# Long convolutions: four value and gate units split for TensorE, low halves by GpSimd, and one more tap of eight tiles moved off VectorE

### What is the reference?

```python
def conformer_conv_mixer(h, w_in, conv_w, conv_b, ln_g, ln_b, w_out):
    proj = h @ w_in                                   # (256, 1024) @ (1024, 6144)
    val, glu_gate, z = jnp.split(proj, 3, axis=-1)    # 2048 channels each
    u = val * jax.nn.sigmoid(glu_gate)
    u = causal_depthwise_conv(u, conv_w) + conv_b     # 31 taps, each channel by itself
    u = jax.nn.silu(layer_norm(u, ln_g, ln_b))
    return (u * jax.nn.silu(z)) @ w_out
...
for i in range(DEPTH):                                # i = 0 and 3 are this mixer
    hn = rms_norm(x, a_norm[j])
    x = x + conformer_conv_mixer(hn, a_w_in[j], ...)
```

### What does the change do?

Units of tiles 5, 8, 10 and 13 of both mixers are split, with both low halves made by GpSimd between its taps four tiles earlier, and the high halves by ScalarE two sigmoids ahead. Before them, inside tiles 0 and 1, ScalarE and GpSimd write `xh` and `xl` from the normed input. Tiles 3, 4, 6, 7, 9, 11, 12 and 14 give 12 taps instead of 11 to ScalarE and GpSimd, and 19 to VectorE.

```diff
+VG_SPLIT = (5, 8, 10, 13)
+ONE_MORE = (3, 4, 6, 7, 9, 11, 12, 14)
...
-                n["vg"].append((group((u_done, j * KE + c + 1)), unit_in(w, [(c * P, P), (E + c * P, P)], True, plain=(ph == 0 or c > 0))))
+                n["vg"].append((group((u_done, j * KE + c + 1)), unit_in(w, [(c * P, P), (E + c * P, P)], c == 0, plain=(c not in VG_SPLIT and (ph == 0 or c > 0)))))
...
-        RESPLIT = (1, 2, 4, 5)
+        RESPLIT = (0, 1, 2, 3, 4, 5)
...
+            elif ph == 3:
+                group_done(act, u)
+            elif ph == 0:
+                pass
...
-        def norm_low(dve, ph, g):
+        def norm_low(dve, ph, g, engine=nc.vector):
...
+        def taps_pool(c):
+            return TAPS_POOL + (c in ONE_MORE)
+
+        def taps_ahead(j, c):
+            return sum(taps_pool(i % KE) for i in range(j * KE + c))
...
                 nc.scalar.activation(csg[:, c % 2, :], bank[g % 2][:, S:2 * S], ACT.Sigmoid).then_inc(sg_done, 1)
+                if c + 2 < KE:
+                    hi_to(act, last(n["vg"][c + 2][1]))
+                if 1 <= c < 3:
+                    for r in (2 * c - 2, 2 * c - 1):
+                        norm_high(act, n["ph"], r, n["vg"][0][1])
...
-                for i in range(TAPS_POOL):
+                for i in range(taps_pool(c)):
...
-                    k = TAPS_DVE + i
-                    m = (j * KE + c) * TAPS_POOL + i
+                    k = TAPS - taps_pool(c) + i
+                    m = taps_ahead(j, c) + i
...
-                first = (j * KE + c) * TAPS_POOL
-                for i in range(2, TAPS_POOL):
-                    if i == TAPS_POOL // 2 and c + 1 < KE:
-                        lo_pool_to(pool, ahead(n["vg"][c + 1][1]))
+                first = taps_ahead(j, c)
+                for i in range(2, taps_pool(c)):
+                    if i in (6, 9) and 2 <= c < KE - 4:
+                        lo_pool_to(pool, hs(n["vg"][5 if c == 2 else c + 4][1])[0 if i == 6 else 1])
...
+                if c < 2:
+                    for r in (2 * c, 2 * c + 1):
+                        norm_low(pool, n["ph"], r, nc.gpsimd)
...
+                    left_out = k >= TAPS - taps_pool(c)
...
+                    if left_out:
+                        continue
...
-                    proj_T(pe, *n["vg"][c], c == j, n["ph"], between=between_halves if (j, c) == (0, 0) else None)
+                    proj_T(pe, *n["vg"][c], c in (j, VG_SPLIT[0]), n["ph"], between=between_halves if (j, c) == (0, 0) else None)
```

More of the change, by code:

```diff
@@ L718, in norm_high @@
             nc.scalar.copy(xh[:, 2 * g:2 * g + 2, :], sqb[:, 2 * g:2 * g + 2, :]).then_inc(xh_done, 1)
-        def norm_low(dve, ph, g):
+        def norm_low(dve, ph, g, engine=nc.vector):
             dve.wait_ge(xh_done, 4 * RESPLIT.index(ph) + g + 1)
-            nc.vector.tensor_tensor(xl[:, 2 * g:2 * g + 2, :], sqb[:, 2 * g:2 * g + 2, :],
+            engine.tensor_tensor(xl[:, 2 * g:2 * g + 2, :], sqb[:, 2 * g:2 * g + 2, :],
                                     xh[:, 2 * g:2 * g + 2, :].bitcast(F32), ALU.subtract).then_inc(xn_done, 1)
@@ L1034, in sigmoid @@
                 g, u = n["vg"][c]
-                act_ahead(act, u)
                 if j == 1 and c == 0:
+                    act_ahead(act, u)
                     raw_wait(act, n["ph"], 0)
@@ L1133, in conf_pool @@
                         .then_inc(tap_done, 3 if i == 3 else 1)
-                pool.wait_ge(tap_done, first + TAPS_POOL)
+                pool.wait_ge(tap_done, first + taps_pool(c))
                 nc.gpsimd.tensor_tensor(accp[:, c % 2, 0, :], accp[:, c % 2, 0, :], accp[:, c % 2, 1, :], ALU.add).then_inc(pool_sum, 1)
+                if c < 2:
+                    for r in (2 * c, 2 * c + 1):
+                        norm_low(pool, n["ph"], r, nc.gpsimd)
             for c in range(KE):
@@ L1162, in gated @@
                 if c >= 4:
-                    wait(dve, tmp_done, (j * KE + c - 3) * TAPS_POOL)
+                    wait(dve, tmp_done, taps_ahead(j, c - 3))
                 nc.vector.tensor_tensor(up[:, c % 4, TAPS - 1:UPW], bank[g % 2][:, 0:S], csg[:, c % 2, :],
@@ L1817, in qk_half @@
                     if G == 1 and b == 0:
-                        pe.wait_ge(xn_done, k // 2 + 1)
+                        pe.wait_ge(xn_done, 4 * RESPLIT.index(n["ph"]) + k // 2 + 1)
                     for r in range(2):
```

### What does the profiler show before the change?

The page is one execution under the profiler, slowest core; times in us unless marked ns, Lnnn a source line. Parts: engine busy times, 40 slices in busy tenths (PEclk is TensorE's granted clock), DMA queues, the critical chain, the costliest instruction groups (busy, mean ns, idle before and its releaser), DMA issues.

```text
span 1454.4 us, 25118 instructions
## 1 busy us (share of the span) xinstructions
PE 1437.9 (99%) x9287; PEld 1284.8 (88%) x9287; DVE 1061.1 (73%) x2236; ACT 848.2 (58%) x1618; POOL 466.5 (32%) x445
## 2 busy tenths in 40 slices
PE   9999999999999999999999999999999999999999
PEld 7888899998889998888998888998997779988887
DVE  5899766555787698888499997665547778786632
ACT  4567666545566455555455677544547766565542
POOL 2777622433233300000046885105652102000043
PEclk9999999999999999999999999999999999999999
DMA  7554464666654568876645544665673234576653
GB/s 209 152 156 146 144 203 149 226 188 149 143 137 149 167 171 217 208 201 186 189 118 145 146 145 144 190 170 174 167 210 117 88 103 142 163 203 174 193 194 106
DMA packets 308109, 239.40 MB, mean 165 GB/s; under 512 B 18017, under 2 KB 286707, under 8 KB 307988
## 3 DMA queue, kind: packets, MB, share of 16 engines
q1 hardware_dynamic: 295816, 228.70, 54.1%
q10 hardware_dynamic: 12172, 9.10, 2.7%
HBM read 236.02 MB, written 1.75 MB: 163 GB/s over the span
## 4 chain that ended last, share of the span: by engine, by line
PE 67%; DVE 22%; issue 5%; ACT 4%; POOL 2%; DMA 1%; DVEq 0%; POOLq 0%; SPq 0%; ACTq 0%
PE bank L821 12%; DVE bank L1224 11%; PE bank L823 6%; PE bank L896 3%; PE bank L898 3%; PE bank L897 3%; PE bank L1804 3%; DVE wlo L381 3%; PE bank L1805 3%; PE bank L1806 3%; PE bank L2164 3%; PE bank L799 3%; PE bank L803 1%; PE bank L2166 1%; PE bank L918 1%
## 5 line engine op out<-in xcount | busy, mean ns | idle before, releaser
L381 POOL TENSOR_TENSOR wlo<-ring,whi 128x1024 fp32r<-128x1024 f32 x87 | 219.0, 2524 | 832.5 <-ACT whi L372 832.4
L372 ACT CAST whi<-ring 128x1024 fp32r<-128x1024 f32 x336 | 344.9, 1046 | 187.5 <-PE bank L1806 46.3
L381 DVE TENSOR_TENSOR wlo<-ring,whi 128x1024 fp32r<-128x1024 f32 (+1 forms) x249 | 306.7, 1252 | 144.7 <-ACT whi L372 144.0
L799 PE MATMUL bank<-sqb,ring 128*128 128x256 f32 x1504 | 331.8, 380 | 1.0 <-DVE sqb L667 0.8
L799 PEld LDWEIGHTS bank<-sqb,ring 128*128 128x128 f32 x1504 | 283.7, 190 | 47.6 <-issue 7.6
L821 PE MATMUL bank<-xhl,whi 128*128 128x512 f32 x768 | 268.0, 395 | 1.4 <-DVE xhl L722 1.4
L1224 DVE SCALAR_TENSOR_TENSOR bank<-scratch,convw,bank 128x256 f32<-128x256 f32 x600 | 240.4, 480 | 0.0
L1132 POOL TENSOR_TENSOR scratch<-scratch 128x256 f32<-128x256 f32 x288 | 199.6, 731 | 98.8 <-ACT scratch L1074 75.1
L823 PE MATMUL bank<-xhl,wlo 128*128 128x256 f32 x768 | 213.4, 278 | 0.0
L821 PEld LDWEIGHTS bank<-xhl,whi 128*128 128x128 f32 x768 | 144.0, 188 | 35.4 <-issue 2.1
L1074 ACT ACTIVATE scratch<-scratch,convw 128x256 f32<-128x256 f32 x320 | 146.3, 500 | 48.0 <-POOL scratch L1132 47.1
(11 more groups left out here) (364 smaller groups left out, 2712.1 us busy)
## 6 DMA issues: line engine op xcount, KB each, us to landing
ring<-in_a_w_in_dram SPq DMA_DIRECT2D x64, 512.0 KB, 5.2
ring<-in_b_w_in_dram SPq DMA_DIRECT2D x32, 1024.0 KB, 6.1
ring<-in_c_w_in_dram SPq DMA_DIRECT2D x64, 512.0 KB, 5.0
ring<-in_w_in_dram SPq DMA_DIRECT2D x26, 1024.0 KB, 5.3
ring<-in_w_ffn_in_dram SPq DMA_DIRECT2D x44, 512.0 KB, 5.0
ring<-in_a_w_in_dram SPq DMA_DIRECT2D x16, 1024.0 KB, 5.1
ring<-in_a_w_out_dram SPq DMA_DIRECT2D x16, 1024.0 KB, 5.4
ring<-in_w_ffn_out_dram SPq DMA_DIRECT2D x10, 1024.0 KB, 4.9
```

The lines of the kernel that those rows point to most:

```text
L372: nc.scalar.copy(piece(whi, h)[:, :, 0:n], src).then_inc(hi_done, 1)
L381: engine.tensor_tensor(piece(wlo, h)[:, :, 0:n], src, piece(whi, h)[:, :, 0:n].bitcast(F32), ALU.subtract).then_inc(done, 1)
L799: mm = nc.tensor.matmul(o, halves[h][1][:, k, :], sqb[:, k, :], start=(k == 0), stop=(k == KD - 1))
```

### How fast was the old version?

| | |
|---|---|
| median of 3 runs | 1458.75 us (1455.9 to 1460.18) |
| profiled execution, its own time | 1456.15 us |
| its span | 1454.4 us |
| TensorE busy | 1437.9 us (99%) |
| VectorE busy | 1061.1 us (73%) |
| ScalarE busy | 848.2 us (58%) |
| GpSimd busy | 466.5 us (32%) |

### Did it help?

Change in run time: +2.3%.

The changed kernel takes 1492.26 us (median of 4, 1490.55 to 1493.85), the kernel before 1457.33 us in the same comparison: ratio 1.0232, 95% interval 1.0217 to 1.0247. The forecast was 1464 us, range 1450 to 1474: the direction held, the size did not, and the time lies 18 us above the range.

A forecast was written before the change was run, and what follows sets the result against it. VectorE, TensorE and GpSimd were taken as nearly level, with GpSimd's low halves lengthening pairs of tiles: about 6 us later a convolution, cut by slack to 2 to 3, 5 us in both; predicted 1464 us, range 1450 to 1474.

The forecast's parts named there:

- what each piece costs: Per long convolution: GpSimd pays 5.6 us for eight taps and 20.2 us for eight low halves; VectorE loses 3.1 us.
- TensorE's gain: Split instead of plain passes save TensorE 1.4 us a unit, 5.5 us a convolution, lost again waiting inside the sixth z unit.
- the term for a pair of tiles with low halves in it: Pairs with tiles 4, 6 and 9: GpSimd needs 20.3, 19.6 and 19.6 us, so each costs 2.4 to 3.1 us more.
- slack at tile 3: Tile 3 begins with some slack, so 2 to 3 us are lost a convolution instead of about 6.
- the light ones: The three light pairs of tiles in a convolution give back 0.5 us each.

### Why the direction was right and the size wrong

**The main cause.** The change cost 34.9 us (1457.33 to 1492.26), and the greater part of it, 23.4 us, goes back to the 16 low halves that GpSimd makes (2.4 us each, 19.0 us in the first convolution). They stand in the middle of its additions of taps, inside tiles 2, 4, 6 and 9 (those for tile 5 three tiles ahead, the others four), and GpSimd's sums and ScalarE's sigmoids pace VectorE and TensorE there. With TensorE's units plain, but high and low halves made all the same, the kernel took 1487.48 us; with those low halves cut to an eighth, 0.46 us each, 1464.05 us. Each low half was shortened by 1.9 us, 30.6 us in all, and 23.4 us came off the time: three quarters of what was taken from GpSimd came off the end. With the high halves cut to an eighth instead, and the low halves whole, it took 1483.91 us, 3.6 us less.

**Right: what each piece costs, but for one left out.** The forecast had 20.2 us of low halves and 5.6 us of taps a convolution for GpSimd; the trace has 19.0 us and 6.0 us (105.9 for 99.9). The forecast left out GpSimd's four low parts of the input, 5.0 us a convolution; they lie in tiles 0 and 1, where GpSimd waited before. With them, the taps, the high halves and short low halves left in, the kernel lost only 4.8 us (1464.05 for 1459.25).

**Right that TensorE's gain is worth nothing, wrong on where it goes.** The forecast had 5.5 us a convolution gained and lost again in a wait for the last tile's sums inside the sixth z unit. The kernel that makes all the halves but multiplies plainly took 1487.48 us, against 1492.26 with the split products: TensorE's shorter work bought nothing. But that wait did not grow: TensorE waited there 0.5 us, and 0.6 before. In the first convolution it waited inside the tiles, 8.2 us for low halves and 5.8 us for gates (0.2 before).

**Wrong: the term for a pair of tiles with low halves in it.** The forecast took the longer of GpSimd's work and VectorE's work as the length of such a pair (20.3, 19.6 and 19.6 us), which fills every wait of GpSimd's with work. It found about 6 us a convolution and kept 2 to 3 of these, counting on slack at tile 3. (A pair before takes 17.3 us by the rows it names, not 17.2.) The slack was there: VectorE's first join came at 75.4 us, and at 75.9 before. The loss lies behind it, and is not 2 to 3 but 16.6 and 16.5 us. From the first join of one pair to that of the next the changed trace has 24.0, 22.4 and 22.9 us in the first convolution, then 16.2 and 14.7 us; before it was 17.1, 17.0, 17.7, 17.0 and 15.1 us. Three pairs are 5 to 7 us longer (in the second convolution 5.9, 3.6 and 5.2 us), not 2.4 to 3.1, and the light ones give back 0.8 and 0.4 us. GpSimd's queue from 66 to 91 us of the changed kernel shows the first of them (start, length; idle time before and what ended it in brackets):

```profile
66.74 0.73 POOL L1152 TENSOR_TENSOR scratch<-scratch 128x256 f32<-128x256 f32 x1
67.42 0.73 POOL L1149 TENSOR_TENSOR scratch<-scratch 128x256 f32<-128x256 f32 x1
69.25 2.10 POOL L1149 TENSOR_TENSOR scratch<-scratch 128x256 f32<-128x256 f32 x3 [1.09 <-ACT scratch L1091]
71.31 2.35 POOL L383 TENSOR_TENSOR wlo<-ring,whi 128x1024 fp32r<-128x1024 f32 x1
73.62 2.12 POOL L1149 TENSOR_TENSOR scratch<-scratch 128x256 f32<-128x256 f32 x3
75.71 2.36 POOL L383 TENSOR_TENSOR wlo<-ring,whi 128x1024 fp32r<-128x1024 f32 x1
78.04 2.11 POOL L1149 TENSOR_TENSOR scratch<-scratch 128x256 f32<-128x256 f32 x3
80.23 0.73 POOL L1152 TENSOR_TENSOR scratch<-scratch 128x256 f32<-128x256 f32 x1
84.75 6.25 POOL L1149 TENSOR_TENSOR scratch<-scratch 128x256 f32<-128x256 f32 x9 [3.79 <-ACT scratch L1091]
```

From sum to sum (L1152), tile 4 takes 13.5 us (66.74 to 80.23), where before it took 7.0 us (L1135, 64.15 to 71.14):

```profile
64.15 0.72 POOL L1135 TENSOR_TENSOR scratch<-scratch 128x256 f32<-128x256 f32 x1
64.83 6.24 POOL L1132 TENSOR_TENSOR scratch<-scratch 128x256 f32<-128x256 f32 x9
71.14 0.72 POOL L1135 TENSOR_TENSOR scratch<-scratch 128x256 f32<-128x256 f32 x1
78.04 6.26 POOL L1132 TENSOR_TENSOR scratch<-scratch 128x256 f32<-128x256 f32 x9 [6.17 <-ACT scratch L1074]
```

Tile 4's sum is what VectorE's second join waits for:

```profile
75.39 0.42 DVE L1198 TENSOR_TENSOR wide<-bank,scratch 128x256 f32<-128x256 f32 x1
80.99 0.42 DVE L1198 TENSOR_TENSOR wide<-bank,scratch 128x256 f32<-128x256 f32 x1 [5.18 <-POOL scratch L1152]
81.33 1.65 DVE L1247 SCALAR_TENSOR_TENSOR bank<-scratch,convw,bank 128x256 f32<-128x256 f32 x4
84.97 0.43 DVE L1184 TENSOR_TENSOR scratch<-bank,scratch 128x256 f32<-128x256 f32 x1 [1.98 <-ACT scratch L1054]
...
105.31 0.42 DVE L1198 TENSOR_TENSOR wide<-bank,scratch 128x256 f32<-128x256 f32 x1 [5.54 <-POOL scratch L1152]
```

Two things were missed.

First, GpSimd's waits before were taken as room. From tile 3 of the first convolution on they were 21.0 us, and 14.7 us of waits stand in the changed kernel: 6.3 us were taken up, against some 20 us of work added there (six low halves and eight additions). Of the 8.8 us for the join 4.8 were used. Those for ScalarE only fell from 12.2 to 10.7 us: GpSimd still waits 3.79 us, for 6.17 before, while ScalarE, held back to tile 4's last taps, issues four DMAs, and new waits come, such as 1.09 us behind two high halves.

Second, the way over ScalarE was left out. `tmp`, the buffer of ScalarE's products, holds four, so ScalarE is never more than four taps ahead of GpSimd, and the sigmoid of the tile two on stands behind three taps of the running tile. When GpSimd is late, so is the sigmoid, then the gate on VectorE, the bank that the gate frees, TensorE's unit, and the next input of GpSimd and ScalarE. The third long pair is lost on this way: the low halves for tile 13 stretch tile 9, the sigmoid of tile 12 comes at 137.1 us, behind three taps of tile 10 and 3.2 us of a z unit's work and table loads that were there before too, and VectorE stands 6.1 us for that gate and not for a join. This second way is read from the traces; no run took it away by itself. In the first convolution VectorE waited 13.9 us for sigmoids (6.4 before, 9.2 with the extra taps and no splits) and 11.8 us for sums of paired tiles (none before).

**The other ways to explain it.** The taps were not the cause: without the splits the kernel took 1457.87 us (ratio 0.9996, 0.9987 to 1.0006). TensorE's waits for late low halves (18.9 us in both convolutions) were not: with plain units and no such wait, 1487.48 us. Nor was the lower clock after its waits: with matmuls that nothing reads put into its waits, which kept the granted clock of 80 to 100 us at 1.00 (2.4 GHz) instead of 0.77, 1495.67 us. GpSimd's work did not slow VectorE's own operations: a tap took 480 ns before and after. Some 5 us that the split products may cost beyond the side work are not settled; the intervals of the two ratios, 1.0232 (1.0217 to 1.0247) and 1.0201 (1.0181 to 1.0222), overlap.

VectorE makes a low half in 1.25 us (mean), GpSimd in 2.50 us, in the same kernel. The Trainium skill, "GPSIMD Engine Reference", section 4.1 Engine selection, puts elementwise work with two inputs on VectorE and calls GpSimd about 2x slower; by these two rows the trace agrees. Low halves on VectorE were not tried here.

### What carries over to other kernels?

An engine that is 80% busy beside a full one may have little room: here some 20 us were added to an engine with 21.0 us of waits, and 6.3 us went into them. Look up what ends each wait before you count it. Where engines hand tiles round in a ring (taps, sums, join, gate, next product) with few buffers, a long operation put into one tile can delay everything by most of its length (23.4 of 30.6 us here), and the light pairs behind it gave back only 0.8 and 0.4 us. Cutting the suspected operation short while nothing reads it prices it directly.

### What did the runs show of the hardware?

TensorE's granted clock fell to its lower level (1.2 GHz) around short waits; its mean from 80 to 100 us of the changed kernel was 0.77. There TensorE stood idle 3.57 us until 85.45 us, and the 32 passes of the next plain unit took 9.73 us, where such a unit takes 7.1 us at the full clock; then it waited 2.93 us, and the first split products came every 0.21 us instead of 0.12.

```profile
85.45 9.73 PE L805 MATMUL bank<-sqb,ring 128*128 128x256 f32 x32 [3.57 <-DVE scratch L1184]
98.11 0.55 PE L809 MATMUL bank<-xhl,whi 128*128 128x256 f32 x1 [2.93 <-POOL wlo L383]
98.46 0.41 PE L810 MATMUL bank<-xhl,whi 128*128 128x256 f32 x1
```

About 3 us of the 36.9 us between the two profiled spans lie between the two convolutions. In the third stage, which the change does not touch, TensorE ran 228 matmuls in 40 us instead of 233, at a granted clock of 1.00 in both. The profiled execution of the kernel with splits and 11 taps ran 232 to 233 there, so this does not come with the splits, and seems to go with the execution; its cause is open.
